# A hybrid encoder block on eight cores: the first value piece used behind the fourth tile of x, keys and queries of group A normed apart, y sums by contiguous adds

## The chip, the cores and the metric

The kernel runs as one program on the 8 cores of one Trainium2 chip. Each core has TensorE (matmuls), VectorE, ScalarE, GpSimd, a queue of SyncE that issues DMAs, and 16 DMA engines. The metric is the device time in microseconds of the slowest core. The kernel before takes 190.41 us, the median of 3 runs (189.73 to 190.83). All views below are of core 2, the slowest of the profiled execution.

## The reference, cut to what matters

```python
def hybrid_layer(x, ...):                       # x: (1, 512, 1024) float32, two requests
    h = rms_norm(x, norm_attn_g)
    proj = h @ w_in                             # 1024 x 2304
    # group A: 8 query heads of 64, 2 key/value heads, global attention
    qa = rope_2d_axial(rms_norm(qa, q_norm_g), s)
    ka = rope_2d_axial(rms_norm(ka, k_norm_g), s)
    ya = global_gqa_attention(qa, ka, va)
    # group B: 8 heads, window of 8 grid rows x 16 columns around each token, learned bias
    yb = neighbourhood_attention(qb, kb, vb, nat_rel_bias, rows)
    y = concatenate([rms_norm(ya, out_norm_a_g), rms_norm(yb, out_norm_b_g)])
    x = x + y @ w_out                           # 1024 x 1024
    u = square(relu(rms_norm(x, norm_mlp_g) @ w_up))   # 1024 x 4096
    return x + u @ w_down                       # 4096 x 1024
# and a final rms_norm over 1024 columns
```

## The kernel before

Two requests of 512 tokens are cut into quarters: each core computes the 128 tokens of its quarter to the end. It needs A's keys and values of all 512 tokens, and B's keys and values of a window of 256 tokens, so those are computed on every core. All weights stream through every core in pieces of 512 KB, 128 rows by 1024 columns of float32 (the 8 tiles of x come together with A's key and value columns, 384 KB each).

A float32 product is made of three passes of a shorter format: an operand is split into a high part and the low remainder, and the product is high by high, high by low and low by high. ScalarE makes the high part of each weight piece (its `split(n)`, L888 and L890), VectorE the low part, the raw piece less the high one (L1116 and L1119), and TensorE runs the passes: L556 for keys and values of A over the tiles of x, L576 (high) and L583 (low) for the query and key pieces, `three` (L536 to L538) for everything behind them. Pieces have numbers, and all three engines go through them in the order of these numbers, because the semaphores `hi_split`, `lo_ready` and `w_used` count pieces. The DMAs are issued in the same order from SyncE's queue (`load_piece`, L497), into a ring of 13 raw slots and some extra ones; a piece waits until the piece that held its slot has been used.

Piece numbers before: 0 to 7 the tiles of x with A's key and value columns; 8 to 19 the query and key pieces, A's four query pieces (`QA_PIECE`) among B's eight (`QK_PIECE`); 20 to 23 B's values, each piece with two blocks of rows (`IN_V`); 24 to 31 w_out (`OUT`); then four quarters each of w_up and w_down.

The order on each engine is written out by hand, one block function for each engine, and every engine takes its instructions strictly in that order. On TensorE: a warm-up of 8 matmuls on ones, the x tiles, the query and key pieces, the first two value blocks (`values_in`), the turn of B's queries and keys (`turn`, transposes by an identity matrix), then scores of B's units 0 to 3 and A's units 4 to 7, the turns of the probabilities (`turn_probs`), the values products, the output products of B and of A, the turn of the residual, and the MLP. The value blocks 2 to 7 stand between these steps, as work for TensorE while the others prepare. VectorE adds the bias and takes the row maxima (`row_maxes`, L1245 for B, L1238 for A), ScalarE takes the exponentials (`exponents`, L975 and L979); the turned probabilities are copied from PSUM by one or the other (`keep_turned`, even numbers by ScalarE at L991, odd ones by VectorE at L1258). `prep_high` and `prep_low` make the two parts of turned queries and keys. A's queries and keys are normed per head (`hss`, `hrms`, `hr`) and rotated on VectorE and GpSimd before the turn. Behind A's values the squares of y are summed over four blocks of 128 columns (`sum_squares`, a reduction over a strided view, L1282), turned into row sums by TensorE (`mean_square`, L695), and the roots (`root_y`, L1004) scale the output products on their way into the residual x (L1340 for B, L1355 for A), which TensorE turns for the MLP (`turn_x1`, L795).

## Time and profile before

| what | us |
|---|---|
| median of 3 runs (range) | 190.41 (189.73 to 190.83) |
| the profiled execution, its own time | 189.38 |
| its span, first to last instruction of core 2 | 187.6 |
| spans of the 8 cores | 186.7 to 187.6 |
| TensorE busy | 178.7 (95%) |
| VectorE busy | 157.8 (84%) |
| ScalarE busy | 146.9 (78%) |
| mean granted clock of TensorE, by core | 0.990 to 0.998 |
| moved from HBM | 51.85 MB, 279 GB/s over the span |

The span is what a core's instructions take; the time of an execution has some 1.8 us around it. Starts in the timelines are us from the span's start. A row's second figure is its duration; since a matmul's end overlaps the next one's start, the step from one start to the next says more of TensorE than durations do. In brackets stands how long the engine was idle ahead of the row and what released it.

### The profile page before, as it was taken

What the parts mean: (1) busy time and instruction counts of PE and PEld (TensorE: products, weight loads), DVE (VectorE), ACT (ScalarE), POOL (GpSimd) and SP (SyncE); (2) the same over time, 40 slices, a digit from 0 to 9 for tenths busy, and PEclk for the clock granted to TensorE, in tenths of its full rate; (3) what the DMA queues carried; (4) which work ended last, traced back from release to release, by engine and by line L of the source; (5) the groups of instructions that cost most, each with busy time, mean ns of one, the idle gap of its engine ahead of it and who ended that gap; (6) DMA issues with size and microseconds to landing.
All of it is one profiled execution on the core that took longest, in us unless ns stands there. A gap on an engine that the chain in (4) does not pass through costs nothing.

```text
span 187.6 us, 2745 instructions; the slowest of 8 cores (186.7 to 187.6 us)
## 1 busy us (share of the span) xinstructions
PE 178.7 (95%) x984; PEld 147.5 (79%) x984; DVE 157.8 (84%) x211; ACT 146.9 (78%) x224; POOL 4.2 (2%) x10
## 2 busy tenths in 40 slices
PE   7899999999989999999999999999999999999980
PEld 7799788878758668788878888888888888888880
DVE  0478986699979998989899999999959998599532
ACT  3689649879579889897699999997899787995112
POOL 0000000030000000000000000000000000000130
PEclk9999999999999999999999999999999999999999
DMA  6899999999999999759999999999999999960003
GB/s 148 236 299 311 315 328 310 308 328 299 324 333 312 316 322 354 283 144 268 347 335 346 316 295 321 367 330 316 286 319 377 325 339 339 335 260 1 3 0 112
DMA packets 16302, 52.56 MB, mean 280 GB/s; under 512 B 1824, under 2 KB 2208, under 8 KB 16288
## 3 DMA queue, kind: packets, MB, share of 16 engines
q1 hardware_dynamic: 16000, 52.12, 86.7%
q10 hardware_dynamic: 288, 0.27, 0.4%
q8 instruction: 8, 0.13, 0.3%
q14 instruction: 6, 0.05, 0.1%
HBM read 51.85 MB, written 0.52 MB: 279 GB/s over the span
## 4 chain that ended last, share of the span: by engine, by line
PE 62%; DMA 15%; ACT 9%; DVE 8%; issue 3%; SPq 1%; ACTq 0%
PE ps L536 18%; PE ps L538 18%; PE ps L537 18%; DMA w_raw<-w_out 10%; DMA w_raw<-xkv 5%; PE ps L576 4%; PE ps L583 2%; PE ps L819 2%; ACT probs L975 2%; DVE negmax L1238 1%; ACT x_hi L907 1%; SPq L497 1%; DVE w_lo L1116 1%; DVE w_lo L1119 1%; DVE turned L1258 1%
## 5 line engine op out<-in xcount | busy, mean ns | idle before, releaser
L1119 DVE TENSOR_TENSOR w_lo<-w_raw,w_hi 128x1024 fp32r<-128x1024 f32 (+1 forms) x58 | 63.1, 1116 | 4.0 <-ACT w_hi L890 3.2
L890 ACT CAST w_hi<-w_raw 128x1024 fp32r<-128x1024 f32 (+1 forms) x58 | 54.6, 969 | 7.5 <-PE ps L538 4.1
L1119 DVE TENSOR_TENSOR late_lo<-late_raw,w_hi 128x1024 fp32r<-128x1024 f32 x24 | 27.9, 1219 | 4.2 <-ACT w_hi L890 4.0
L536 PE MATMUL ps<-w_hi,uT_hi 128*128 128x512 f32 (+1 forms) x72 | 26.7, 371 | 0.0
L538 PE MATMUL ps<-w_hi,uT_lo 128*128 128x512 f32 (+1 forms) x72 | 26.4, 367 | 0.0
L890 ACT CAST w_hi<-late_raw 128x1024 fp32r<-128x1024 f32 x24 | 24.4, 1059 | 2.3 <-PE ps L538 2.1
L536 PE MATMUL ps<-w_hi,x1T_hi 128*128 128x512 f32 x64 | 25.2, 394 | 0.0
L538 PE MATMUL ps<-w_hi,x1T_lo 128*128 128x512 f32 x64 | 25.0, 390 | 0.0
L537 PE MATMUL ps<-w_lo,x1T_hi 128*128 128x512 f32 x42 | 16.3, 389 | 0.0
L537 PE MATMUL ps<-late_lo,uT_hi 128*128 128x512 f32 (+1 forms) x44 | 15.9, 362 | 0.0
L538 PEld LDWEIGHTS ps<-w_hi,uT_lo 128*128 128x128 f32 x72 | 13.5, 188 | 2.4
L536 PEld LDWEIGHTS ps<-w_hi,uT_hi 128*128 128x128 f32 x72 | 13.5, 188 | 2.3
L536 PEld LDWEIGHTS ps<-w_hi,x1T_hi 128*128 128x128 f32 x64 | 12.0, 188 | 2.7 <-DVE early_lo L1119 0.2
L538 PEld LDWEIGHTS ps<-w_hi,x1T_lo 128*128 128x128 f32 x64 | 12.0, 188 | 2.6
L1135 DVE SCALAR_TENSOR_TENSOR x_lo<-w_raw,norm_gain_sb,x_hi 128x512 fp32r<-128x512 f32 x8 | 6.0, 751 | 8.8 <-ACT x_hi L907 8.8
L888 ACT ACTIVATE w_hi<-w_raw,tables 128x1024 fp32r<-128x1024 f32 x8 | 9.2, 1151 | 3.7 <-issue 3.2
L537 PE MATMUL ps<-w_lo,uT_hi 128*128 128x512 f32 (+1 forms) x28 | 10.5, 374 | 0.0
L1116 DVE SCALAR_TENSOR_TENSOR w_lo<-w_raw,tables,w_hi 128x1024 fp32r<-128x1024 f32 x8 | 10.1, 1272 | 0.3 <-ACT w_hi L888 0.3
L576 PE MATMUL ps<-w_hi,x_hi 128*128 128x512 f32 x32 | 10.0, 394 | 0.0
L583 PE MATMUL ps<-w_lo,x_hi 128*128 128x512 f32 x32 | 9.5, 398 | 0.5 <-DVE w_lo L1119 0.5
L576 PE MATMUL ps<-w_hi,x_lo 128*128 128x512 f32 x32 | 9.9, 390 | 0.0
L537 PEld LDWEIGHTS ps<-late_lo,uT_hi 128*128 128x128 f32 x44 | 8.3, 188 | 1.4
(154 smaller groups left out, 331.8 us busy)
## 6 DMA issues: line engine op xcount, KB each, us to landing
w_raw<-w_up SPq DMA_DIRECT2D x21, 512.0 KB, 18.3
late_raw<-w_down SPq DMA_DIRECT2D x19, 512.0 KB, 14.2
w_raw<-w_in SPq DMA_DIRECT2D x16, 512.0 KB, 16.0
w_raw<-w_down SPq DMA_DIRECT2D x13, 512.0 KB, 16.4
w_raw<-w_out SPq DMA_DIRECT2D x8, 512.0 KB, 20.3
w_raw<-xkv SPq DMA_DIRECT2D x8, 384.0 KB, 9.0
early_raw<-w_up SPq DMA_DIRECT2D x6, 512.0 KB, 16.0
late_raw<-w_up SPq DMA_DIRECT2D x5, 512.0 KB, 10.7
```

What stands on the lines that cost most here:

```text
L536: nc.tensor.matmul(out, a_hi, b_hi, start=first, stop=False, skip_group_check=shared)
L537: nc.tensor.matmul(out, a_hi, b_lo, start=False, stop=False, skip_group_check=shared)
L538: return nc.tensor.matmul(out, a_lo, b_hi, start=False, stop=last, skip_group_check=shared)
L576: nc.tensor.matmul(ps[bank][:, :], x[:, k, tok(t)], hi(n)[:, c0:c0 + BANK], start=first and x is x_hi, stop=False)
L583: mm = nc.tensor.matmul(ps[bank][:, :], x_hi[:, k, tok(t)], lo(n)[:, c0:c0 + BANK], start=False, stop=last)
L819: mm = nc.tensor.transpose(ps[UT_BANKS[h]][:, j * P:(j + 1) * P], u[:, c % 2, (4 * h + j) * P:(4 * h + j + 1) * P], ident[:, :])
L888: ins = nc.scalar.mul(hi(n), raw(n), out_row_gain(n))
L890: ins = nc.scalar.copy(hi(n), raw(n))
L975: nc.scalar.activation(probs[:, b % P_SLOTS, unit % 2 * WIN:(unit % 2 + 1) * WIN], sB[:, unit % SB_SLOTS, :], ACT.Exp, bias=negmax[:, col] ...
L1116: ins = nc.vector.scalar_tensor_tensor(lo(n), raw(n), out_row_gain(n), hi(n).bitcast(F32), ALU.mult, ALU.subtract)
L1119: ins = nc.vector.tensor_tensor(lo(n), raw(n), hi(n).bitcast(F32), ALU.subtract)
L1135: nc.vector.scalar_tensor_tensor(x_lo[:, k, :], x_raw(k), x_gain(k), x_hi[:, k, :].bitcast(F32), ALU.mult, ALU.subtract).then_inc(x_lo_rea ...
```

## The change

The diff has six parts.

1. The first value piece (two blocks, 512 KB) gets number 4 and stands behind the fourth tile of x in every order: DMA queue, both splits, and TensorE, where `first_values` runs its 12 matmuls between the fourth and fifth tile. The query and key pieces get an order in which A's last query piece stands behind B's last. SyncE issues the rotation tables ahead of A's last query piece and the identity behind it.
2. The warm-up has 11 matmuls instead of 8 and another bank.
3. A's keys are normed, rotated, turned and split apart from A's queries, and ahead of them.
4. On VectorE the low part of the last value piece moves behind the first row maxima, and that of the second w_out piece behind the low parts of A's keys and queries. On ScalarE the load of the Exp table moves from ahead of B's scaling to just ahead of the last value piece's split, and the copy 11 of turned probabilities moves from VectorE to ScalarE.
5. The value blocks on TensorE move forward by one step each: three stand ahead of B's turn (two of them in the x phase), the last one ahead of A's turn. The turn of probabilities 2 stands ahead of A's first scores, `scale_rows` ahead of the third values product of each group, B's mean square behind B's last output product.
6. The strided sum of y's squares becomes two adds, of 256 and then 128 columns, with a semaphore between them.

```diff
-QK_PIECE = [DT, DT + 2, DT + 4, DT + 6, DT + 8, DT + 9, DT + 10, DT + 11]
-QA_PIECE = [DT + 1, DT + 3, DT + 5, DT + 7]
-IN_V = 2 * DT + QA_PIECES
-V_PIECES = DT // 2
-OUT = IN_V + V_PIECES
+KV_PIECE = [0, 1, 2, 3, 5, 6, 7, 8]
+V_PIECE = [4, 21, 22, 23]
+QK_PIECE = [9, 10, 11, 12, 14, 16, 18, 19]
+QA_PIECE = [13, 15, 17, 20]
+OUT = 2 * DT + 2 * QA_PIECES
...
-WARM_UP = 8
+WARM_UP = 11
...
-PREP_QB, PREP_KB0, PREP_KB1, PREP_QA, PREP_KA = range(5)
+PREP_QB, PREP_KB0, PREP_KB1, PREP_KA, PREP_QA = range(5)
...
-            for n in range(IN_KV, IN_V):
+            for n in range(0, QA_PIECE[3]):
                 load_piece(n)
             sp.dma_start(tables[:, :], tables_c).then_inc(tables_landed, 16)
+            load_piece(QA_PIECE[3])
             sp.dma_start(ident[:, :], ident_c).then_inc(ident_landed, 16)
-            load_piece(IN_V)
-            load_piece(IN_V + 1)
+            load_piece(V_PIECE[1])
...
+            def first_values():
+                n = V_PIECE[0]
+                halves = [(k, tuple((VB_BANKS[t], t, k * V_COLS) for t in range(2))) for k in range(2)]
+                for k, outs in halves:
+                    high_passes(n, k, outs, k == 0)
+                for k, outs in halves:
+                    mm = low_pass(n, k, outs, False)
+                mm.then_inc(w_used, 1)
...
-            for i in range(QA_PIECES):
-                project_qk(i)
+            for k in range(4):
+                project_x(k)
+            first_values()
+            for k in range(4, DT):
+                project_x(k)
+            for k in range(3):
+                project_qk(k)
+            mean_squares_x()
+            project_qk(3)
+            pe.wait_ge(x_rms_ready, 1)
+            for i in range(3):
                 project_qa(i)
-                if i == 1:
-                    mean_squares_x()
-            for k in range(QA_PIECES, DT):
-                project_qk(k)
+                project_qk(4 + i)
+            project_qk(7)
+            project_qa(3)
...
-            values_in(0)
-            values_in(1)
+            values_in(2)
             pe.wait_ge(ident_landed, 16)
             pe.wait_ge(qkb_ready, 3)
             turn(PREP_QB, lambda j: qkb[:, 0, j * P:(j + 1) * P])
             for prep in (PREP_KB0, PREP_KB1):
                 turn(prep, lambda j: qkb[:, 1 + j % 2, (2 * (prep - PREP_KB0) + j // 2) * P:
                                          (2 * (prep - PREP_KB0) + j // 2 + 1) * P])
-            values_in(2)
             values_in(3)
+            values_in(4)
             pe.wait_ge(prep_lo, PREP_KB0 + 1)
             scores(0)
-            values_in(4)
+            values_in(5)
             scores(1)
-            values_in(5)
+            values_in(6)
             pe.wait_ge(prep_lo, PREP_KB1 + 1)
             pe.wait_ge(max_ready, 2)
             scores(2)
             turn_probs(0)
-            values_in(6)
+            values_in(7)
             pe.wait_ge(max_ready, 4)
+            pe.wait_ge(keys_turned, 1)
+            turn(PREP_KA, lambda j: pj_kv[:, j * KV:j * KV + KVH * HD])
             pe.wait_ge(queries_turned, 1)
             turn(PREP_QA, lambda j: pj_q[:, j * P:(j + 1) * P])
-            pe.wait_ge(keys_turned, 1)
-            turn(PREP_KA, lambda j: pj_kv[:, j * KV:j * KV + KVH * HD])
             turn_probs(1)
-            values_in(7)
 
             pe.wait_ge(max_ready, 6)
             scores(3)
-            pe.wait_ge(prep_lo, PREP_KA + 1)
+            turn_probs(2)
+            pe.wait_ge(prep_lo, PREP_QA + 1)
             scores(4)
-            turn_probs(2)
             values_b(0)
...
+            scale_rows(GRP_B)
             values_b(2)
-            scale_rows(GRP_B)
             values_b(3)
...
+            scale_rows(GRP_A)
             values_a(2)
-            scale_rows(GRP_A)
             values_a(3)
             out_b(0)
             out_b(1)
             out_b(2)
+            out_b(3)
             mean_square(GRP_B)
-            out_b(3)
             mean_square(GRP_A)
...
+                if k == 3:
+                    split(V_PIECE[0])
...
             exponents(2)
+            prep_high(PREP_KA, kT_hi[:, :])
             prep_high(PREP_QA, qT_hi[:, :, :].rearrange("p j q -> p (j q)"))
-            prep_high(PREP_KA, kT_hi[:, :])
...
             keep_turned(10)
+            keep_turned(11)
             split(OUT + 5)
...
+            def sum_keys():
+                dve.wait_ge(head_sq_ready, 1)
+                nc.vector.reduce_sum(hss[:, AH:], rt[:, 0, AH * HD:].rearrange("p (h d) -> p h d", d=HD),
+                                     AX_X).then_inc(hss_ready, 1)
...
+            sum_queries()
             prep_low(PREP_QB, flat(qbT_lo[:, :, :]), flat(qbT_hi[:, :, :]))
             for i, prep in enumerate((PREP_KB0, PREP_KB1)):
                 prep_low(prep, flat(kbT_lo[:, 2 * i:2 * i + 2, :]), flat(kbT_hi[:, 2 * i:2 * i + 2, :]))
-            split(IN_V + 3)
+            scale_queries()
...
-                nc.vector.reduce_sum(y_sum[:, g, :], square[:, g, :].rearrange("p (j q) -> p q j", j=4), AX_X).then_inc(
+                nc.vector.tensor_tensor(square[:, g, 0:2 * P], square[:, g, 0:2 * P], square[:, g, 2 * P:],
+                                        ALU.add).then_inc(y_half_sum, 1)
+                dve.wait_ge(y_half_sum, g + 1)
+                nc.vector.tensor_tensor(y_sum[:, g, :], square[:, g, 0:P], square[:, g, P:2 * P], ALU.add).then_inc(
                     y_sum_ready, 1)
...
             row_maxes(0)
+            split(V_PIECE[3])
             rotate_queries()
             add_query_parts()
             row_maxes(1)
             row_maxes(2)
             split(OUT)
+            prep_low(PREP_KA, kT_lo[:, :], kT_hi[:, :])
+            prep_low(PREP_QA, flat(qT_lo[:, :, :]), flat(qT_hi[:, :, :]))
             split(OUT + 1)
-            prep_low(PREP_QA, flat(qT_lo[:, :, :]), flat(qT_hi[:, :, :]))
-            prep_low(PREP_KA, kT_lo[:, :], kT_hi[:, :])
             keep_turned(1)
...
             yT_low(GRP_B)
-            split(OUT + 4)
-            keep_turned(11)
-            split(OUT + 5)
+            splits(OUT + 4, OUT + 6)
             scale_y(GRP_A)
```

How the instructions stand now is shown at three places. The first is VectorE from the low parts of B's first queries and keys (qbT_lo, kbT_lo) to the rotation of A's queries (rt from pj and the table tab_q); w_lo is the low part of a weight piece, sB the scores with the bias and their row maxima. Before:

```order
L1221 SCALAR_TENSOR_TENSOR qbT_lo<-ps,qbT_hi 128x512 [waits prep_hi]
L1223 TENSOR_TENSOR kbT_lo<-ps,kbT_hi 128x512 [waits prep_hi] x2
L1119 TENSOR_TENSOR w_lo<-w_raw,w_hi 128x1024 [waits hi_split]
L1245 ISA sB,negmax<-ps,biasm 128x256 [waits bias_landed0,scores_done]
L1245 ISA negmax 128x1
L1245 ISA sB,negmax<-ps,biasm 128x256 [waits scores_done]
L1245 ISA negmax 128x1
L1189 TENSOR_TENSOR rt<-pj,tab_q 128x512 [waits heads_scaled]
L1192 TENSOR_TENSOR rt<-pj,tab_q 128x16x16 x2
```

Now:

```order
L1193 TENSOR_REDUCE hss<-rt 128x8 [waits head_sq_ready]
L1259 SCALAR_TENSOR_TENSOR qbT_lo<-ps,qbT_hi 128x512 [waits prep_hi]
L1261 TENSOR_TENSOR kbT_lo<-ps,kbT_hi 128x512 [waits prep_hi] x2
L1205 RECIPROCAL hr<-hrms 128x8 [waits hrms_ready]
L1207 TENSOR_TENSOR pj<-pj,hr 128x512 [waits hr_ready]
L1284 ISA sB,negmax<-ps,biasm 128x256 [waits bias_landed0,scores_done]
L1284 ISA negmax 128x1
L1284 ISA sB,negmax<-ps,biasm 128x256 [waits scores_done]
L1284 ISA negmax 128x1
L1141 TENSOR_TENSOR w_lo<-w_raw,w_hi 128x1024 [waits hi_split]
L1223 TENSOR_TENSOR rt<-pj,tab_q 128x512 [waits heads_scaled]
```

The split of the last value piece (w_lo) has moved from ahead of the four rows of maxima to behind them; the sum (hss) and the scaling (hr) of A's queries have come into the stretch.

The second place is VectorE behind the third maxima, where the low parts of A's queries and keys (qT_lo, kT_lo) are made and probabilities 1 are copied (turned). Before:

```order
L1245 ISA sB,negmax<-ps,biasm 128x256 [waits probs_ready,scores_done]
L1245 ISA negmax 128x1
L1116 SCALAR_TENSOR_TENSOR w_lo<-w_raw,tables,w_hi 128x1024 [waits hi_split] x2
L1221 SCALAR_TENSOR_TENSOR qT_lo<-ps,qT_hi 128x512 [waits prep_hi]
L1223 TENSOR_TENSOR kT_lo<-ps,kT_hi 128x512 [waits prep_hi]
L1258 COPY turned<-ps 128x512 [waits probs_turned]
L1302 TENSOR_SCALAR vb<-ps,rstd 128x512 [waits w_used]
L1245 ISA sB,negmax<-ps,biasm 128x256 [waits probs_ready,scores_done]
```

Now:

```order
L1284 ISA sB,negmax<-ps,biasm 128x256 [waits probs_ready,scores_done]
L1284 ISA negmax 128x1
L1138 SCALAR_TENSOR_TENSOR w_lo<-w_raw,tables,w_hi 128x1024 [waits hi_split]
L1261 TENSOR_TENSOR kT_lo<-ps,kT_hi 128x512 [waits prep_hi]
L1259 SCALAR_TENSOR_TENSOR qT_lo<-ps,qT_hi 128x512 [waits prep_hi]
L1138 SCALAR_TENSOR_TENSOR w_lo<-w_raw,tables,w_hi 128x1024 [waits hi_split]
L1297 COPY turned<-ps 128x512 [waits probs_turned]
L1345 TENSOR_SCALAR vb<-ps,rstd 128x512 [waits w_used]
```

The pair of splits of the first two w_out pieces is torn: the second stands behind both low parts, and the keys' low part is ahead of the queries'.

The third place is ScalarE behind the last exponentials of A, where the high part of B's y (yT_hi) is made and the turned probabilities 10 and 11 are copied. Before:

```order
L991 COPY turned<-ps 128x512 [waits values_done,probs_turned]
L1009 CAST yT_hi<-y 128x512 [waits y_written]
L888 ACTIVATE w_hi<-w_raw,tables 128x1024 [waits w_used,w_landed2]
L991 COPY turned<-ps 128x512 [waits values_done,probs_turned]
L888 ACTIVATE w_hi<-w_raw,tables 128x1024 [waits w_used,w_landed3]
L995 COPY square<-ps 128x512 [waits scales_done]
L888 ACTIVATE w_hi<-w_raw,tables 128x1024 [waits w_used,w_landed4]
L1009 CAST yT_hi<-y 128x512 [waits y_written]
L999 ACTIVATE square<-y 128x512 [waits y_written] x2
```

Now:

```order
L1012 COPY turned<-ps 128x512 [waits values_done,probs_turned]
L1030 CAST yT_hi<-y 128x512 [waits y_written]
L907 ACTIVATE w_hi<-w_raw,tables 128x1024 [waits w_used,w_landed2]
L1012 COPY turned<-ps 128x512 [waits values_done,probs_turned] x2
L907 ACTIVATE w_hi<-w_raw,tables 128x1024 [waits w_used,w_landed3]
L1016 COPY square<-ps 128x512 [waits scales_done]
L907 ACTIVATE w_hi<-w_raw,tables 128x1024 [waits w_used,w_landed4]
L1030 CAST yT_hi<-y 128x512 [waits y_written]
L1020 ACTIVATE square<-y 128x512 [waits y_written] x2
```

A second copy stands behind the first, and every row below it is one copy further back on this engine.

## Rows read from the trace of the kernel before

**Rows 1.** The page's busy times of TensorE, and ScalarE's groups of high splits.

```profile
PE 178.7 (95%) x984; PEld 147.5 (79%) x984; DVE 157.8 (84%) x211; ACT 146.9 (78%) x224; POOL 4.2 (2%) x10
...
L890 ACT CAST w_hi<-w_raw 128x1024 fp32r<-128x1024 f32 (+1 forms) x58 | 54.6, 969 | 7.5 <-PE ps L538 4.1
...
L888 ACT ACTIVATE w_hi<-w_raw,tables 128x1024 fp32r<-128x1024 f32 x8 | 9.2, 1151 | 3.7 <-issue 3.2
```

**Rows 2.** Busy time by stretches: us, each engine (count), granted clock, DMA share, GB/s.

```profile
46.00:60.00 14.00, 13.32 (x81) 10.23 (x80) 12.71 (x30) 10.15 (x23) 0.00 (x0) 1.00 1.01 328
60.00:72.00 12.00, 12.00 (x110) 8.13 (x108) 11.96 (x23) 10.38 (x25) 0.00 (x0) 1.00 1.01 319
72.00:90.00 18.00, 17.83 (x129) 14.69 (x126) 16.64 (x26) 15.87 (x28) 0.00 (x0) 1.00 0.84 253
```

**Rows 3.** TensorE's waits: line, releaser, us in total, times, longest.

```profile
PE ps L556 <- ACT w_hi L890: 1.2, 2, 0.9
...
PE ps L652 <- ACT probs L975: 0.6, 1, 0.6
PE ps L583 <- DVE w_lo L1119: 0.5, 2, 0.3
PE ps L678 <- DVE turned L1258: 0.2, 1, 0.2
```

**Rows 4.** The chain that ended last, around the second w_out piece.

```profile
54.14 1.15 ACT w_hi L888
```

**Rows 5.** TensorE's timeline: start, us, line, operation, what released it.

```profile
1.03 3.78 PE L549 MATMUL ps<-ones 128*128 128x128 f32 x16 [1.03 <-POOL ones L1442]
...
13.62 0.71 PE L556 MATMUL ps<-w_hi,x_hi 128*128 128x256 f32 x4 [0.26 <-ACT w_hi L890]
...
44.78 0.39 PE L536 MATMUL ps<-w_hi,x_hi 128*128 128x512 f32 x1
...
46.14 1.47 PE L620 MATMUL ps<-ident,qkb 128*128 128x128 f32 x12
...
88.17 0.60 PE L795 MATMUL ps<-ident,x 128*128 128x128 f32 x4
...
89.98 0.39 PE L536 MATMUL ps<-w_hi,x1T_hi 128*128 128x512 f32 x1
```

**Rows 6.** ScalarE's timeline.

```profile
10.31 0.72 ACT L907 ACTIVATE x_hi<-w_raw,norm_gain_sb 128x512 fp32r<-128x512 f32 x1 [0.17 <-DMA w_raw<-xkv]
...
12.45 0.72 ACT L907 ACTIVATE x_hi<-w_raw,norm_gain_sb 128x512 fp32r<-128x512 f32 x1 [0.59 <-DMA w_raw<-xkv]
...
59.14 0.58 ACT L958 CAST kT_hi<-ps 128x512 fp32r<-128x512 f32 x1
...
81.58 1.28 ACT L1044 ACT_TABLE_LOAD   x1
```

**Rows 7.** VectorE's timeline.

```profile
50.20 1.22 DVE L1119 TENSOR_TENSOR w_lo<-w_raw,w_hi 128x1024 fp32r<-128x1024 f32 x1
...
52.62 0.76 DVE L1192 TENSOR_TENSOR rt<-pj,tab_q 128x256 f32<-128x256 f32 x2
...
54.02 0.42 DVE L1245 CUSTOM_DVE_ANT_0 sB<-ps,biasm 128x256 f32<-128x256 f32 x1
...
55.95 0.42 DVE L1245 CUSTOM_DVE_ANT_0 sB<-ps,biasm 128x256 f32<-128x256 f32 x1 [1.16 <-ACT probs L975]
...
56.77 2.48 DVE L1116 SCALAR_TENSOR_TENSOR w_lo<-w_raw,tables,w_hi 128x1024 fp32r<-128x1024 f32 x2
...
60.48 0.68 DVE L1258 COPY turned<-ps 128x512 f32<-128x512 f32 x1
...
80.53 2.05 DVE L1282 TENSOR_REDUCE y_sum<-square 128x128 f32<-128x512 f32 x2
...
84.21 0.17 DVE L1333 RECIPROCAL y_rstd<-y_rms 128x1 f32<-128x1 f32 x1 [0.44 <-ACT y_rms L1004]
...
87.06 0.88 DVE L1355 SCALAR_TENSOR_TENSOR x<-ps,y_rstd,x 128x256 f32<-128x256 f32 x2
```

More of the change, by code:

```diff
@@ L490, in load_piece @@
                     sp.wait_ge(w_used, AFTER[n])
-                if n >= RAW_SLOTS and SLOT[n] < DT and landings(n) == 2:
-                    sp.wait_ge(x_sq_ready, SLOT[n] + 1)
-                dst, src = w_raw[:, SLOT[n], 0:X_ROW] if n < DT else raw(n), piece(n)
+                held_before = [m for m in range(n) if SLOT[m] == SLOT[n]]
+                if held_before and held_before[-1] in KV_PIECE:
+                    sp.wait_ge(x_sq_ready, KV_PIECE.index(held_before[-1]) + 1)
+                dst, src = w_raw[:, SLOT[n], 0:X_ROW] if n in KV_PIECE else raw(n), piece(n)
                 if len(src.shape) == 3:
@@ L1291, in _ @@
             row_maxes(0)
+            split(V_PIECE[3])
             rotate_queries()
```

136 lines of the change are left out of this document (75 added, 61 removed).

## The prediction

> **What bounds the kernel now.** I read core 2, the slowest, first in the table of busy time: TensorE is busy for 178.7 of 187.6 us [rows 1], so little can be won except where it waits. The table by stretches shows what stands beside it: from 46 us the DMA engines are full (share 1.01), from 60 to 72 VectorE is as full as TensorE (11.96 of 12), and from 72 to 90 it is idle for 1.36 of 18 [rows 2]. The list of waits says where TensorE stands still: 1.2 us for the high halves of x tiles, of which 0.9 ahead of the first one, 0.6 for B's first softmax, 0.5 for two low halves, 0.2 for a VectorE copy of A's last turned probabilities; the MLP is not in it [rows 3]. Then come the chain that ended last and the timelines. The chain passes the landing of the second w_out piece, at 54.14 [rows 4], and goes from there through ScalarE and VectorE to that copy. So between 54 us and the output products a stream of weights and the two engines behind it set the pace. Two times are to be kept in mind: 46.14, where TensorE turns B's queries and keys, and 89.98, where the MLP begins [rows 5]. Behind 89.98 the change moves nothing, so its worth is the shift of that one start.
>
> **The change, part by part.**
>
> *TensorE up to B's turn.* Before, two blocks of the values (12 three-pass matmuls) stand ahead of the turn; now three do, two of them in the x phase. The extra block costs 44.78 to 46.14, +1.36 us [rows 5]. The work put forward fills three waits: 0.26 at 13.62 [rows 5] and the two for low halves, 0.5 together [rows 3]: -0.76. A new wait comes ahead of the first values, since their 512 KB land behind the fourth tile. ScalarE takes the fourth tile at 10.31 and the fifth, held by its landing, at 12.45 [rows 6]: 2.14 us for 384 KB, so 2.85 for 512 KB, landing at 13.2; a cast takes 0.97 [rows 1], so the high half is there at 14.1. TensorE is through with the fourth tile at 13.36 (13.62 less its wait [rows 5]): a wait of 0.8. At the other end, 512 KB at the 328 GB/s of a later stretch [rows 2] take 1.6 us, the half is there at 12.9 and nothing is waited for. I take 0.5, nearer to the row of the same phase. The turn comes +1.1 later (bounds +0.6 to +1.4). The longer filler, by the 3.78 us of the eight matmuls [rows 5], takes 1.4 us more and ends at 6.2 instead of 4.8, so of it 0.9 lie in the wait for the first tile and 0.5 push that tile back; both end in the wait for the first values, which covers them. Without that cover they would cost 0.5.
>
> *VectorE between the turn and A's scores.* Two value blocks stand between the turn and B's first scores as before, so the first row maxima, which ran right behind the split at 50.20, come at about 52.0, held now by TensorE, not at 51.3. The split of the last value piece (1.22 [rows 7]) now lies behind them, and the rotation of the queries behind that. Before, first maxima and rotation ended at 54.02, 2.7 us behind the start of the maxima; now it is 52.0 + 2.7 + 1.1 = 55.8: the second maxima are +1.8. The third were held for 1.16 by ScalarE until 55.95 [rows 7]; that slack takes most of it up, and they begin at about 56.5.
>
> The decisive edit follows. Before, VectorE ran the splits of the first two w_out pieces back to back (56.77, 2.48 for both), met the high parts of A's queries and keys, the last of which ScalarE made at 59.14, just as they came, and was at the copy of turned probabilities at 60.48 [rows 6, 7]. Now one split stands ahead, and it ends near 58.4. ScalarE cannot be earlier: the landing at 54.14 stays, as the stream in front of it is full [rows 2, 4], and the second unit's exponentials wait for maxima that come at 56.5 where they ran behind the first unit's at some 56.2; I put it 0.35 later. The keys' high part, now in the first place, is ready at about 59.4. VectorE idles for 1.0; the second split, whose high half has been there since 55.3 [rows 4], is queued behind the waiting instruction. Two low parts (0.6 each, from 59.25 to 60.48 [rows 7]) and the split (1.24) follow, and the copy comes at 61.8: +1.3. Bounds: +0.9 if ScalarE is not later at all, +1.8 if the whole shift of the second maxima goes through. From there VectorE has no gap up to 72 [rows 2], so +1.3 reaches A's last maxima.
>
> *The copy that TensorE waited for.* The last copy of A's turned probabilities goes from VectorE to ScalarE, where it stands right behind the copy before it (a ScalarE operation of that size takes 0.58 [rows 6]). On VectorE it stood behind several microseconds of other work, so +1.3 at the maxima does not arrive whole: I put the last values product +0.2 later than before. Bounds: -1.06 and +1.3. The first is TensorE by itself: the waits removed, 0.76 + 0.6 + 0.2 = 1.56 [rows 3, 5], less the new 0.5.
>
> *From the output products to the MLP.* VectorE has lost a copy here, yet the scaling of A's y stands behind the split of the sixth w_out piece, which needs ScalarE's cast, itself one copy later. ScalarE's chain (squares of y, a cast, a table load [rows 6], another cast, the root) is then +1.2. VectorE already waits 0.44 for that root, at 84.21, so it begins the residual at +1.2; from 84.21 to the end of A's half of the residual at 87.94 it is 3.7 [rows 7], while the turn on TensorE stood at 88.17 [rows 5] with 0.2 to spare. Shifted: ready at 89.1, TensorE there at 88.4, a wait of 0.7. I take 0.6; bounds 0 and 0.9. The mean square behind the last B product moves 0.1 us of TensorE and no wait.
>
> *The y sums.* Two strided sums take 2.05 together. Two adds over 256 columns took 0.76 [rows 7], 0.38 each; the second add of a group has half the columns, so a group costs 0.76 at most and 0.57 by columns, and both save 0.5 to 0.9. They stand ahead of the VectorE wait for the root, which ScalarE sets, so in the forecast they give nothing. The Trainium skill, VectorE: DVE Perf Modes, section "The DRAIN you can't avoid", speaks against splitting one operation: a flush of the pipeline follows each, and the next does not start before it. By it the two adds of a group run whole, at most twice 0.42, and the saving shrinks to 0.4; no run here shows which.
>
> *Edits costed at nothing.* The separate norms of keys and queries add a root, a reciprocal and a sum, each no longer than half the sum they replace, on engines that wait there for landings. The Exp table load goes in front of the last value split, into an idle 3.2 us of ScalarE (the group of w_out casts [rows 1]). A table load takes 1.28 [rows 6]; if the cover fails, so much falls on that split and on VectorE behind it.
>
> Sum: +0.2 + 0.6 = +0.8 at 89.98, and so at the end. The profiled execution took 189.38, 1.03 under the median of the runs shown; it would become 190.2, and the median 190.41 + 0.8 = **191.2**. About 0.95 us (0.5%) is what a measurement of this kernel can tell from no change.
>
> **The rivals.**
>
> *TensorE alone decides (faster).* If ScalarE has the keys' high part by 58.4, VectorE does not idle and its copy at 60.5 is on time; the copy taken off it covers the rest. The place is VectorE's first low part of A's keys, the point is 58.4, the price the bound above: -1.06, 189.35. For it: the waits that the work put forward fills are all in the list. Against it: the same work of ScalarE was done half a microsecond ahead of 59.14 before [rows 6], at 58.6, and none of it is shorter.
>
> *The whole delay goes through (slower).* If the last copy finds ScalarE as late as VectorE, the output products start about 0.9 later, and the residual adds 0.7: +1.6, 192.0. It decides from 0.9 at the output products on. For it: VectorE has no slack from 60 to 72 [rows 2]. Against it: the copy has left that engine.
>
> *The delay is absorbed (no change).* Of 72 to 90 us VectorE is idle for 1.36 [rows 2]; with 0.6 for the copy and 0.7 for the sums, the delay of 1.3 can be gone by the residual if ScalarE's root is not held as well. Only +0.2 is left, 190.6; if the sums save 0.4 by the page's rule, 190.9.
>
> **How the numbers follow.** Forecast 0.45, its own range +0.3 to +1.4 (190.7 to 191.8), of which 0.28 lies within 0.5% and 0.17 above. Faster rival 0.17. Whole delay 0.20. Absorbed 0.14, within 0.5%. The remaining 0.04, slower, is for a late first value piece or an uncovered table load. Faster 0.17, same 0.42, slower 0.41. The range goes from the faster rival, 189.4, to the whole delay with the upper bound of 0.9 at the residual and some room, 192.3.
>
> **What would show it.** B's turn at 47.2; a wait of up to 0.8 before the first values; VectorE idle from 58.4 to 59.4 ahead of the keys' low part, and its copy at 61.8; the wait for the last copy gone or moved to ScalarE's line; a new TensorE wait of about 0.6 before the residual's turn; the MLP at 90.8. The prediction is wrong if TensorE reaches the output products earlier than before, or if that copy of VectorE stands at 60.5 or earlier.

## The result, and the profile after

The changed kernel takes 192.06 us, the median of 6 runs (191.47 to 192.32), against 189.71 (189.57 to 190.83) for the kernel before in as many: a ratio of 1.0123, with a 95% interval of 1.0097 to 1.0150. It is slower, by 2.35 us, where +0.8 was forecast. Ratios, here and below, compare executions in the chip's faster state alone; medians are of all.

| | before | after |
|---|---|---|
| core 2: B's turn starts | 46.14 | 48.49 |
| core 2: output products start | 78.01 | 79.69 |
| core 2: MLP starts | 89.98 | 92.12 |
| mean of 8 cores: B's turn starts | 46.23 | 47.84 |
| mean of 8 cores: first product of B's values starts | 61.89 | 63.88 |
| mean of 8 cores: output products start | 77.25 | 79.27 |
| mean of 8 cores: MLP starts | 89.24 | 91.65 |
| core 2: span | 187.6 | 189.8 |
| slowest core's span | 187.6 (core 2) | 190.2 (core 7) |

The first view is the list of TensorE's waits of the changed kernel, core 2, to be laid beside [rows 3]; the columns are the same.

```profile
PE ps L687 <- DVE vb L1345: 1.6, 1, 1.6
PE ps L562 <- ACT w_hi L909: 1.3, 2, 1.0
PE ps L542 <- DVE w_lo L1141: 1.1, 1, 1.1
PE ps L571 <- ACT w_hi L909: 1.0, 1, 1.0
PE ps L555 <- POOL ones L1483: 1.0, 1, 1.0
PE ps L675 <- ACT turned L1012: 0.4, 1, 0.4
```

Three waits of [rows 3] are gone: the one for low halves of query pieces, the one for B's first softmax, the one for VectorE's last copy. Those for high halves of x tiles (L562) add up to 1.3, for 1.2 before: the 0.26 ahead of the fifth tile has gone and 0.29 ahead of the second has come. Four others have come: 1.0 for the first value piece's high half (L571), 1.1 for the low half of the second value piece (L542), 1.6 for B's values (vb, L687), 0.4 for a copy of ScalarE. On all 8 cores the second is 1.1 to 1.3 and the third 1.6; the first differs, from nothing to 1.1, 0.5 by the mean. The next fence is TensorE's timeline of the same core and tells where they stand.

```profile
14.46 0.73 PE L571 MATMUL ps<-w_hi,x_hi 128*128 128x512 f32 x2 [1.04 <-ACT w_hi L909]
...
46.97 0.50 PE L542 MATMUL ps<-w_hi,x_hi 128*128 128x512 f32 x1 [1.06 <-DVE w_lo L1141]
...
48.49 1.47 PE L643 MATMUL ps<-ident,qkb 128*128 128x128 f32 x12
...
64.53 0.66 PE L687 MATMUL ps<-turned,vb 128*64 128x128 f32 x8 [1.57 <-DVE vb L1345]
...
79.69 0.50 PE L542 MATMUL ps<-w_hi,yT_hi 128*128 128x512 f32 x1
...
90.07 0.83 PE L814 MATMUL ps<-ident,x 128*128 128x128 f32 x4
...
92.12 0.39 PE L542 MATMUL ps<-w_hi,x1T_hi 128*128 128x512 f32 x1
```

Against [rows 5], B's turn is +2.35 late, of which 1.06 is the wait at 46.97, one value block ahead of it. That figure belongs to one core of one execution each: by the mean of the 8 cores the turn is 1.6 late, and in u_pair and n_sums below, which are the changed kernel up to the turn, it stands at 46.75 to 48.13. The residual's turn is +1.90, the MLP +2.14; the span grew by 2.2, so nothing behind the MLP's start changed. VectorE's timeline of the changed kernel shows who made TensorE wait at 46.97 and at 64.53.

```profile
43.15 1.22 DVE L1141 TENSOR_TENSOR w_lo<-w_raw,w_hi 128x1024 fp32r<-128x1024 f32 x1
44.29 0.68 DVE L1212 TENSOR_TENSOR rt<-pj,tab_k 128x512 f32<-128x512 f32 x1
44.89 0.89 DVE L1216 TENSOR_TENSOR rt<-pj,tab_k 128x128 f32<-128x128 f32 x4
45.70 1.22 DVE L1141 TENSOR_TENSOR w_lo<-w_raw,w_hi 128x1024 fp32r<-128x1024 f32 x1
...
53.29 0.42 DVE L1284 CUSTOM_DVE_ANT_0 sB<-ps,biasm 128x256 f32<-128x256 f32 x1 [0.82 <-PE ps L661]
...
60.64 0.69 DVE L1261 TENSOR_TENSOR kT_lo<-ps,kT_hi 128x512 fp32r<-128x512 f32 x1 [0.86 <-ACT kT_hi L975]
61.25 0.68 DVE L1259 SCALAR_TENSOR_TENSOR qT_lo<-ps,qT_hi 128x512 fp32r<-128x512 f32 x1
61.85 1.27 DVE L1138 SCALAR_TENSOR_TENSOR w_lo<-w_raw,tables,w_hi 128x1024 fp32r<-128x1024 f32 x1
63.04 0.68 DVE L1297 COPY turned<-ps 128x512 f32<-128x512 f32 x1
63.64 0.74 DVE L1345 TENSOR_SCALAR vb<-ps,rstd 128x512 f32<-128x512 f32 x1
```

The split that TensorE needs at 46.97 is the row at 45.70. Ahead of it VectorE rotates A's keys (44.29 to 45.70), which TensorE turns at 59.38. The torn pair is there as forecast: VectorE idles for 0.86 at the keys' low part, and the second w_out split (61.85) stands ahead of the copy (63.04, forecast 61.8) and of vb, for which TensorE waits. The first row maxima now stand at 53.29 and waited 0.82 for TensorE: by then VectorE had no work left to hide a late turn with. In the kernel before, on the same core, these are the rows of the first maxima, of vb, and of TensorE's first product of B's values, which waits for nothing:

```profile
51.33 0.42 DVE L1245 CUSTOM_DVE_ANT_0 sB<-ps,biasm 128x256 f32<-128x256 f32 x1
...
61.08 0.74 DVE L1302 TENSOR_SCALAR vb<-ps,rstd 128x512 f32<-128x512 f32 x1
...
62.65 0.66 PE L664 MATMUL ps<-turned,vb 128*64 128x128 f32 x8
```

One thing in [rows 3 and 4] was core 2's alone. From B's turn to the copy of probabilities 1 the kernel before takes 13.4 on the seven other cores and 14.34 on core 2, which is also the only one with a wait for B's first softmax. The changed kernel takes 14.55 to 14.56 on all eight. So behind the turn the change costs 1.15 up to that copy on seven cores, and core 2 shows only 0.2 of it.

### The profile page after: what moved, and what is told of

The parts are those of the page before. It is cut to its first block, busy times and chain, and to the rows that moved or that the text cites. A ratio compares the mean times of both kernels' runs of the same rounds, so it can differ in the third digit from the quotient of the medians.

```text
span 190.2 us, 2762 instructions; the slowest of 8 cores (188.5 to 190.2 us)
## 1 busy us (share of the span) xinstructions
PE 179.7 (94%) x990; PEld 149.0 (78%) x990; DVE 157.2 (83%) x214; ACT 147.1 (77%) x226; POOL 4.4 (2%) x10
## 4 chain that ended last, share of the span: by engine, by line
PE 75%; DVE 9%; DMA 6%; ACT 5%; issue 2%; SPq 1%; ACTq 0%
PE ps L542 18%; PE ps L544 18%; PE ps L543 18%; DMA w_raw<-w_in 6%; DVE w_lo L1141 4%; PE ps L571 3%; PE ps L562 3%; PE ps L675 3%; PE ps L701 2%; PE ps L838 2%; ACT w_hi L909 2%; PE ps L578 2%; PE ps L687 1%; ACT probs L996 1%; PE ps L657 1%
## 5 line engine op out<-in xcount | busy, mean ns | idle before, releaser
L542 PE MATMUL ps<-w_hi,uT_hi 128*128 128x512 f32 (+1 forms) x72 | 26.7, 371 | 0.0
L542 PE MATMUL ps<-w_hi,x1T_hi 128*128 128x512 f32 x64 | 25.2, 394 | 0.0
L542 PEld LDWEIGHTS ps<-w_hi,uT_hi 128*128 128x128 f32 x72 | 13.5, 188 | 2.3
L542 PEld LDWEIGHTS ps<-w_hi,x1T_hi 128*128 128x128 f32 x64 | 12.0, 188 | 2.7 <-DVE early_lo L1141 0.2
L571 PE MATMUL ps<-w_hi,x_hi 128*128 128x512 f32 x36 | 11.3, 395 | 1.1 <-ACT w_hi L909 1.1
L571 PE MATMUL ps<-w_hi,x_lo 128*128 128x512 f32 x36 | 11.1, 390 | 0.0
L578 PE MATMUL ps<-w_lo,x_hi 128*128 128x512 f32 x36 | 10.3, 389 | 0.0
L543 PEld LDWEIGHTS ps<-w_lo,x1T_hi 128*128 128x128 f32 x42 | 7.9, 188 | 1.6
```

The lines of the kernel that those rows point to most:

```text
L542: nc.tensor.matmul(out, a_hi, b_hi, start=first, stop=False, skip_group_check=shared)
L543: nc.tensor.matmul(out, a_hi, b_lo, start=False, stop=False, skip_group_check=shared)
L571: nc.tensor.matmul(ps[bank][:, :], x[:, k, tok(t)], hi(n)[:, c0:c0 + BANK], start=first and x is x_hi, stop=False)
L578: mm = nc.tensor.matmul(ps[bank][:, :], x_hi[:, k, tok(t)], lo(n)[:, c0:c0 + BANK], start=False, stop=last)
```

## The experiments

Two theories stood against each other. LATE TURN: the time is lost ahead of B's turn, and everything behind moves with it. TORN PAIR: the order behind the third maxima loses it, as the prediction had it. All runs are timed against the kernel before.

| run | ratio to before | 95% interval | median, us |
|---|---|---|---|
| changed kernel | 1.0123 | 1.0097 to 1.0150 | 192.06 |
| u_values | 1.0086 | 1.0055 to 1.0117 | 190.37 |
| u_pair | 1.0069 | 1.0043 to 1.0096 | 190.13 |
| u_keys | 1.0101 | 1.0046 to 1.0156 | 190.24 |
| u_all3 | 1.0040 | 1.0003 to 1.0077 | 189.07 |
| n_sums | 1.0123 | 1.0092 to 1.0153 | 191.39 |
| n_copy | 1.0147 | 1.0116 to 1.0178 | 191.91 |
| n_warm | 1.0138 | 1.0106 to 1.0170 | 191.70 |
| all_plus | 0.9980 | 0.9965 to 0.9994 | 188.42 |
| b_block | 1.0058 | 1.0036 to 1.0081 | 190.12 |
| plus_vb | 0.9948 | 0.9927 to 0.9969 | 187.92 |
| plus_vb_3 | 0.9932 | 0.9905 to 0.9958 | 187.73 |
| b_late | 1.0011 | 0.9987 to 1.0035 | 189.02 |

The kernel before had medians of 188.8 to 188.9 in the runs of this table behind the first row, and 189.71 in that of the changed kernel; so runs are compared by their ratios, of which 0.001 is 0.19 us.

### u_values: the third value block behind the turn again

```diff
-            values_in(2)
             pe.wait_ge(ident_landed, 16)
...
+            values_in(2)
             values_in(3)
-            values_in(4)
```

(and each later block one step back.)

> The changed kernel with the third value block behind B's turn again (two blocks ahead of it, as before the change); all else as changed. Theory LATE TURN (the time is lost ahead of B's turn, where TensorE waits 1.06 us for the low half of the second value piece, and everything behind it moves with it): the turn falls from 48.5 to about 45.9, TensorE's wait of 1.57 for vb shrinks, and the time falls by 1.0 to 2.0 us against the changed kernel's 192.1, to 190.1 to 191.1. Theory TORN PAIR (VectorE's order behind the third maxima costs it, as the prediction had it): the turn moves but the copy on VectorE stays near 63, and the time falls by less than 0.5.

Measured: 1.0086, some 0.7 us below the changed kernel, between the two theories' numbers; the intervals overlap. On the cores other than core 2 (which waited 3.9 for the scaled queries in the profiled execution) the turn came at 45.07 to 46.59, and TensorE's wait for vb shrank to 0.3 to 0.9. A wait of 0.7 to 1.5 for the scaled queries (qkb) came instead, ahead of the turn. From the turn to VectorE's copy these cores take 14.6 to 15.2, where the changed kernel takes 14.55. So part of what the earlier turn gives is lost again on VectorE: the late turn is part of the loss, not all of it.

### u_pair: both w_out splits back to back again

```diff
             split(OUT)
+            split(OUT + 1)
             prep_low(PREP_KA, kT_lo[:, :], kT_hi[:, :])
             prep_low(PREP_QA, flat(qT_lo[:, :, :]), flat(qT_hi[:, :, :]))
-            split(OUT + 1)
```

> The changed kernel with the split of the second w_out piece again ahead of the low parts of A's keys and queries on VectorE; all else as changed. TORN PAIR: VectorE's idle 0.86 ahead of the keys' low part is used by the split, the copy of probabilities 1 comes 1.2 to 1.3 earlier, and the time falls by 1.2 or more. LATE TURN: only the idle 0.86 comes back, 0.6 to 0.9 at vb, and the time falls by 0.9 at most, since the maxima are still held by a turn at 48.5.

Measured: 1.0069, 1.0 us below the changed kernel, between the two theories' numbers (0.9 at most, 1.2 or more). VectorE's timeline on core 2, where B's turn stands at 46.98:

```profile
57.00 2.48 DVE L1138 SCALAR_TENSOR_TENSOR w_lo<-w_raw,tables,w_hi 128x1024 fp32r<-128x1024 f32 x2
59.39 0.69 DVE L1261 TENSOR_TENSOR kT_lo<-ps,kT_hi 128x512 fp32r<-128x512 f32 x1
59.99 0.69 DVE L1259 SCALAR_TENSOR_TENSOR qT_lo<-ps,qT_hi 128x512 fp32r<-128x512 f32 x1
60.59 0.68 DVE L1297 COPY turned<-ps 128x512 f32<-128x512 f32 x1
```

The idle time ahead of the keys' low part is gone, and from the turn to the copy it is 13.61 (60.59 less 46.98) where the changed kernel takes 14.55. That is the pair's own price, 0.9, and it is the same on all 8 cores. TensorE's wait for vb fell with it from 1.6 to 0.4 on every core. The wait of 1.1 to 1.3 ahead of the turn is still there in this kernel.

### u_keys: the second value piece split ahead of the keys' rotation

```diff
-            rotate_keys()
             split(V_PIECE[1])
+            rotate_keys()
             add_key_parts()
```

> The changed kernel with the split of the second value piece ahead of the rotation of A's keys on VectorE; all else as changed. LATE TURN: the wait of 1.06 ahead of the third value block goes, the turn falls to 47.4, and the time falls by 0.6 to 1.1. TORN PAIR: the turn moves, the time falls by less than 0.3.

Measured: 1.0101, 0.4 below the changed kernel with an interval that holds both theories: by its time it tells nothing. (Three of its four executions took 190.1 to 190.3, 0.9 below the changed kernel's ratio; the fourth took 192.2.) TensorE's waits on core 2 tell that the edit did what it says:

```profile
PE ps L687 <- DVE vb L1345: 1.6, 1, 1.6
PE ps L555 <- POOL ones L1483: 1.0, 1, 1.0
PE ps L675 <- ACT turned L1012: 0.4, 1, 0.4
PE ps L571 <- ACT w_hi L909: 0.3, 1, 0.3
PE ps L562 <- ACT w_hi L909: 0.3, 1, 0.3
```

The 1.1 for the low half is not in it, nor on any other core, and nothing else was moved to remove it. So the wait ahead of the turn was VectorE's order, not a landing. The 1.6 for vb stayed on all 8 cores: TensorE came earlier and VectorE with it.

### u_all3: all three

```diff
-            rotate_keys()
             split(V_PIECE[1])
+            rotate_keys()
...
+            split(OUT + 1)
             prep_low(PREP_KA, kT_lo[:, :], kT_hi[:, :])
...
-            values_in(2)
             pe.wait_ge(ident_landed, 16)
```

> All three of the edits before in one kernel (third value block behind the turn, both w_out splits back to back, second value piece split ahead of the rotation). LATE TURN: what is left of the change is its fillers and shorter sums; the time falls by 1.8 to 2.8 against the changed kernel and comes out within 0.5 of the kernel before. TORN PAIR: the same as the run with the pair alone, within 0.4.

Measured: 1.0040, 1.6 us below the changed kernel, less than LATE TURN had and more than the pair alone, though the intervals of the two overlap. By the medians (189.07 against 188.8) it is 2.1 below, which LATE TURN had; two executions of 191.0 and 191.4 pull the ratio up. TORN PAIR by itself falls. LATE TURN, which left the pair 0.6 to 0.9, is at its edge in u_pair. The edits are worth 0.7, 1.0 and 0.4 apart and 1.6 to 2.1 together, and no core waits for vb any more: both mechanisms are real, and what they cost adds up as far as these runs can tell. What is left, 0.75 us by the ratio and 0.3 by the medians, is looked for below.

### b_block: the late turn alone, in the kernel before

```diff
             values_in(1)
+            values_in(2)
...
-            values_in(2)
             values_in(3)
+            values_in(4)
             pe.wait_ge(prep_lo, PREP_KB0 + 1)
             scores(0)
```

(and each later block one step forward.)

> The kernel before with one edit: every value block on TensorE one step earlier, so that the third stands ahead of B's turn and none behind A's turn. The low half that it needs is there in time, so no wait comes with it and the turn moves by the 1.36 us of a block, to about 47.5. LATE TURN: VectorE, full from B's turn on, passes on what its first maxima lose, 0.5 to 1.2 us slower than before. Rival, EQUAL WORK: the same matmuls in another order on the fullest engine, and the block behind A's turn is saved: within 0.3 us of before or faster.

Measured: 1.0058, 1.1 us slower, at the upper end of LATE TURN; EQUAL WORK falls. The same matmuls, on an engine that is busy 95% of the time, cost 1.1 us when six of them go from behind A's turn to ahead of B's. TensorE's waits on core 2 say where it comes back:

```profile
PE ps L634 <- DVE kT_lo L1223: 0.6, 1, 0.6
PE ps L678 <- DVE turned L1258: 0.4, 1, 0.4
```

The first stands where the block was taken away: TensorE reaches A's scores and VectorE has not made the keys' low part. All 8 cores show both. From B's turn to the output products TensorE takes 30.8, as the kernel before does on seven cores (30.9), with six matmuls fewer: VectorE's work sets that time, and the late turn goes through whole. The block behind A's turn was cover.

### n_sums, n_copy, n_warm: the steps costed at nothing or as a help

```diff
-                nc.vector.tensor_tensor(square[:, g, 0:2 * P], square[:, g, 0:2 * P], square[:, g, 2 * P:],
-                                        ALU.add).then_inc(y_half_sum, 1)
-                dve.wait_ge(y_half_sum, g + 1)
-                nc.vector.tensor_tensor(y_sum[:, g, :], square[:, g, 0:P], square[:, g, P:2 * P], ALU.add).then_inc(
+                nc.vector.reduce_sum(y_sum[:, g, :], square[:, g, :].rearrange("p (j q) -> p q j", j=4), AX_X).then_inc(
```

> The changed kernel with the strided sums of y's squares again in place of the two adds; all else as changed. By the prediction's step the sums lie ahead of a VectorE wait for ScalarE's root (1.08 us in the changed kernel) and are worth nothing: within 0.4 us of the changed kernel, VectorE's wait for the root shrinking from 1.1 to about 0.5. Rival: the sums are on the path to the root, then 0.6 slower.

Measured: 1.0123, the changed kernel's own ratio. VectorE's timeline of the changed kernel, then that of n_sums, both of core 2:

```profile
83.03 0.42 DVE L1321 TENSOR_TENSOR square<-square 128x256 f32<-128x256 f32 x1
83.49 0.29 DVE L1324 TENSOR_TENSOR y_sum<-square 128x128 f32<-128x128 f32 x1
83.70 0.42 DVE L1321 TENSOR_TENSOR square<-square 128x256 f32<-128x256 f32 x1
84.15 0.29 DVE L1324 TENSOR_TENSOR y_sum<-square 128x128 f32<-128x128 f32 x1
84.36 1.28 DVE L1138 SCALAR_TENSOR_TENSOR w_lo<-w_raw,tables,w_hi 128x1024 fp32r<-128x1024 f32 x1
86.72 0.17 DVE L1374 RECIPROCAL y_rstd<-y_rms 128x1 f32<-128x1 f32 x1 [1.08 <-ACT y_rms L1025]
```

```profile
81.36 2.06 DVE L1321 TENSOR_REDUCE y_sum<-square 128x128 f32<-128x512 f32 x2
83.34 1.27 DVE L1138 SCALAR_TENSOR_TENSOR w_lo<-w_raw,tables,w_hi 128x1024 fp32r<-128x1024 f32 x1
85.05 0.16 DVE L1371 RECIPROCAL y_rstd<-y_rms 128x1 f32<-128x1 f32 x1 [0.43 <-ACT y_rms L1025]
```

The adds take 1.33 where the sums take 1.98, and the 0.65 saved is waited for two rows later: 1.08 against 0.43.

```diff
             keep_turned(10)
-            keep_turned(11)
```

(on ScalarE; on VectorE it stands between the splits of the fifth and sixth w_out piece again.)

> The changed kernel with the last copy of A's turned probabilities on VectorE again, behind the split of the fifth w_out piece. By the prediction's step the move to ScalarE takes it off the delayed engine: TensorE's last values products wait 0.4 to 0.8 for it, the output products come that much later, and the time grows by 0.2 to 0.6, less what ScalarE's root gains by a copy less (0.47). Rival: the move was a loss, since ScalarE's chain to the root sets the residual; then 0.3 to 0.5 faster.

Measured: 1.0147, 0.45 above the changed kernel, as the step had it, though the intervals overlap. TensorE's waits show 0.6 for that copy, of VectorE's making. From the output products to the MLP the kernel takes 12.0 again, as before the change, where the changed kernel takes 12.4: the residual paid for the copy's move to ScalarE.

```profile
PE ps L698 <- DVE turned L1293: 0.6, 1, 0.6
```

```diff
-WARM_UP = 11
+WARM_UP = 8
```

> The changed kernel with 8 warm-up matmuls instead of 11. By the prediction's step the longer filler ends in the wait for the first value piece and is worth nothing either way: within 0.4 us of the changed kernel. Rival: the x phase is faster with the longer filler, then 0.5 to 1.5 slower without it.

Measured: 1.0138, within 0.3 of the changed kernel, so the longer filler is worth nothing that these runs can tell. Its 11 matmuls took 4.64 on core 2 of the changed kernel, not the 5.2 worked out. With 8 matmuls of filler the first two passes of the first tile of x step by 0.55 on five cores and by 0.99 on three; with 11, in the changed kernel, by 0.7 or more on five.

### all_plus: the three undone, and two waits behind them removed

```diff
-            splits(20, 23)
+            splits(20, 22)
...
                 nc.scalar.mul(qkb[:, i, :], ps[bank][:, :], rstd[:, t:t + 1]).then_inc(qkb_ready, 1)
+            split(22)
...
-            splits(OUT + 4, OUT + 6)
+            split(OUT + 4)
             scale_y(GRP_A)
+            split(OUT + 5)
```

> The changed kernel with the three edits undone that cost it (third value block behind the turn, both w_out splits back to back, second value piece split ahead of the keys' rotation), and two new ones: ScalarE scales B's queries and keys ahead of its split of the third value piece, and VectorE scales A's y ahead of the sixth w_out piece's split. LATE TURN and TORN PAIR together: TensorE's wait of 0.7 for the scaled queries goes and the residual's turn comes 0.4 earlier, so 0.3 to 0.9 faster than with the three undone alone, 187.7 to 188.6 where the kernel before has 188.3. If VectorE, full from 42 to 62 us, sets the pace, the first of the two is worth nothing and only 0.2 to 0.5 come.

Measured: 0.9980 with its interval below 1, 1.1 below u_all3 by the ratios and 0.8 by the medians, where 0.3 to 0.9 and 0.2 to 0.5 were expected. The wait for the scaled queries stayed at 0.7 on every core, so that edit missed: ScalarE began to scale when TensorE ended B's last query piece, and its three operations take 1.84 against TensorE's 1.36 of A's last piece. What went is VectorE's wait for the root: 1.1 on every core in u_all3, none in all_plus. From the residual's turn to the MLP TensorE took 1.82 again, as before, instead of 2.06.

### plus_vb, plus_vb_3, b_late: is VectorE the bound?

plus_vb is all_plus with one operation moved:

```diff
             nc.scalar.mul(vb[:, 0, :], ps[VB_BANKS[0]][:, :], rstd[:, 0:1]).then_inc(vb_ready, 1)
+            nc.scalar.mul(vb[:, 1, :], ps[VB_BANKS[1]][:, :], rstd[:, 1:2]).then_inc(vb_ready, 1)
...
-            dve.wait_ge(w_used, OUT)
-            nc.vector.tensor_scalar(vb[:, 1, :], ps[VB_BANKS[1]][:, :], rstd[:, 1:2], None, ALU.mult).then_inc(
-                vb_ready, 1)
```

> The kernel all_plus with the scaling of the second half of B's values on ScalarE instead of VectorE (0.66 us of VectorE in a stretch where it is full, into ScalarE's idle 1.1 us there). If VectorE sets the pace from the turn to A's last maxima, 0.4 to 0.7 us faster than all_plus. If TensorE does, within 0.2.

Measured: 0.9948, 0.6 below all_plus, as it was expected if VectorE sets the pace; the two intervals just touch. From B's turn to the output products the kernel takes 30.64 by the mean of the cores, all_plus 31.07: of the 0.66 us taken from VectorE, 0.4 is seen there.

plus_vb_3 differs from it by the place of the blocks:

```diff
+            values_in(2)
             pe.wait_ge(ident_landed, 16)
...
-            values_in(2)
             values_in(3)
+            values_in(4)
```

> As plus_vb, but with the third value block ahead of B's turn as in the changed kernel, which fills TensorE's wait of 0.7 for the scaled queries. If VectorE sets the pace, the turn comes 0.7 later and the time is 0.3 to 0.7 above plus_vb. If TensorE does, the wait of 0.7 is saved and it is 0.2 to 0.7 below plus_vb.

Measured: 0.9932, the fastest of all, 1.3 us below the kernel before; against plus_vb the intervals overlap, so which place of the third block is better stays open. The 0.3 to 0.7 above plus_vb, which was expected if VectorE still sets the pace, did not come. Its TensorE waits on core 2:

```profile
PE ps L571 <- ACT w_hi L909: 0.9, 1, 0.9
PE ps L562 <- ACT w_hi L909: 0.7, 2, 0.4
PE ps L657 <- DVE qT_lo L1261: 0.3, 1, 0.3
PE ps L687 <- ACT vb L1045: 0.2, 1, 0.2
```

Beside the warm-up nothing is left but the x phase and 0.5 us. The third block ahead of the turn, with the low half there in time and VectorE relieved, is no loss that these runs can tell. The parts of the change that were not undone by themselves (A's keys apart from the queries, the place of the table load, the order of the query pieces) are in this kernel too.

b_late takes the kernel before and only the edits behind B's turn: the copy 11 and the second half of vb on ScalarE, the two adds, A's y scaled ahead of the sixth w_out split.

```diff
             keep_turned(10)
+            keep_turned(11)
...
             split(OUT + 4)
-            keep_turned(11)
-            split(OUT + 5)
             scale_y(GRP_A)
+            split(OUT + 5)
```

> The kernel before with only edits behind B's turn: the last copy of A's turned probabilities and the second half of B's values on ScalarE, the y sums by two adds, A's y scaled ahead of the sixth w_out split. VectorE loses 0.66 us in its full stretch and 0.6 at the copy that TensorE waited for: 0.3 to 0.9 us faster than before. If the gain of all_plus came from the first value piece in the x phase instead, within 0.3 of before.

Measured: 1.0011, no change: the expectation of 0.3 to 0.9 faster missed. Three things are seen. From B's turn to the first product of B's values it takes 15.5, as the kernel before does on seven cores, and neither waits for vb: in the old order TensorE comes there late enough, so relieving VectorE of vb buys nothing. The copy gives 0.23 (15.13 against 15.36 from there to the output products); in the step from the output products to the residual's turn it lost 0.42 (10.58 against 10.16 on core 2). And its waits in the x and query phases are still the old order's: a mean of 1.8 us over the 8 cores, as in the kernel before (1.9) and b_block (1.9), where the eleven kernels with the first value piece put forward have 0.8 to 1.8, 1.2 by the mean. So the first value piece does fill waits there, some 0.7 us; in plus_vb the wait of 0.7 for the scaled queries stands against it, and the turn comes at 45.4 as in b_late. How much of plus_vb's gain is whose was not taken apart.

## Why the prediction was right in direction and wrong in size

*TensorE up to B's turn, +1.1 (bounds to +1.4): measured +2.35 on core 2, +1.6 by the mean of the cores. This step failed.* The block's 1.36 and the wait for the first values were in it (0.5 taken, 0.8 as the upper end; 1.04 measured on core 2, its cast beginning at 13.36 where a landing at 13.2 was worked out, and 0.5 by the mean of the cores). What was not in it is the 1.06 at 46.97, 1.1 to 1.3 on all cores. The step asked when the pieces land, and not which low half the extra block needs and what stands ahead of it on VectorE: the rotation of A's keys, 1.4 us. On u_keys that wait is gone with nothing else moved.

*VectorE's order, +1.3 at the copy: right in kind and place, and late by what the turn was late.* Idle 0.86 for 1.0; the copy at 63.04, +2.56 in all. Counted from B's turn, 14.6 was forecast (61.8 less 47.2) and 14.55 measured, on all cores. u_pair puts the price of the torn pair itself at 0.9 to 1.0. The landing at 54.14, by which ScalarE was to be held, delayed that copy on core 2 alone and in that execution; in the changed kernel both w_out casts of core 2 begin at 53.23 and run without a break, and it is the exponentials, waiting for maxima, that hold the keys' high part.

*The copy that TensorE waited for, +0.2 at the output products: measured +1.68 on core 2, +2.0 by the mean. This failed as well.* The last copy was on time on ScalarE, as n_copy confirms; but TensorE had been stopped earlier. The value block that stood behind A's turn is gone, so TensorE reaches B's first values product 14.5 after B's turn, not 15.5 as on seven cores before (14.46 on core 2, its start less its wait), and it needs vb, which VectorE makes right behind the copy at 63.04. The prediction carried the delay to A's last maxima along VectorE, and did not ask what TensorE needs from VectorE on the way. Before, on core 2, that product stood at 62.65 with vb made at 61.08 to 61.82. In u_pair, where VectorE gets to vb 0.9 earlier, the wait is 0.4.

*The residual, +0.6: measured +0.46* (2.14 less 1.68), of the size forecast: VectorE's wait for the root grew from 0.44 [rows 7] to 1.08. It does not show as the one wait of about 0.6 that was to be seen: half of it lies ahead of the residual's turn (10.38 for 10.16 from the output products), half within and behind it (2.05 for 1.81 up to the MLP). n_copy and all_plus have neither.

*The sums* are worth nothing, as forecast. The measured saving, 0.65 for two groups, lies within the 0.5 to 0.9 worked out from rows, above the 0.4. The second add of a group begins 0.46 after the first, whose length is 0.42. The two operations of [rows 7] that the prediction took for adds are multiplications by the table; they are as wide, do not depend on each other, and take 0.42 each and 0.76 together, so the second starts some 0.34 behind the first. The Trainium skill (VectorE: DVE Perf Modes, "The DRAIN you can't avoid") has the next operation start only when the pipeline of the one before is empty, and adds that one which is not held starts earlier. The dependent pair agrees with the first of these, the independent pair with the second.

*The rivals.* TensorE alone did not decide. The delay was not absorbed. The whole delay's condition, 0.9 at the output products, was met; its mechanism was not, since ScalarE had the last copy on time and the loss was made at the turn and at vb. That its 192.0 is so near to 192.06 is luck. It is luck as well that the time lies in the range given: the range reached 1.9 above the 190.41 it started from and the shift is 2.35, but the kernel before came out at 189.71 over six executions.

## What to carry to other kernels

Work pulled forward brings its operands' due times with it: for each block that goes ahead, look up the last operand it needs, the engine that makes it, and what stands ahead of that in its queue. When a delay is carried along one full engine, list on the way every hand-over to the bound engine, not the last alone; here the first of them, vb, decided. Work that covers another engine's lateness, like the value block behind A's turn, is missed when it moves: 1.1 us in b_block for the same matmuls. And before a sum is built on one core's rows, look whether the other cores show them: here the wait for B's first softmax, and the 0.9 that was lost up to the copy behind the landing at 54.14, were core 2's alone.

## What the runs showed of the hardware that was not expected

On core 7, the slowest of the profiled execution, the granted clock of TensorE fell behind the wait for vb. The view is the table by stretches of the changed kernel, core 7, columns as in [rows 2]; the wait is the second fence's row.

```profile
60.00:62.00 2.00, 1.98 (x19) 1.44 (x19) 1.50 (x3) 2.00 (x4) 0.00 (x0) 1.00 1.01 293
62.00:64.00 2.00, 0.80 (x6) 0.32 (x6) 2.00 (x3) 0.57 (x1) 0.00 (x0) 1.00 1.01 299
64.00:66.00 2.00, 1.62 (x14) 1.25 (x14) 2.00 (x7) 1.39 (x5) 0.00 (x0) 0.76 0.96 297
66.00:68.00 2.00, 2.00 (x12) 1.15 (x10) 1.71 (x4) 2.00 (x6) 0.00 (x0) 0.50 1.01 322
68.00:70.00 2.00, 2.00 (x18) 1.19 (x14) 2.00 (x5) 1.22 (x3) 0.00 (x0) 0.89 1.02 340
```

```profile
64.38 0.66 PE L687 MATMUL ps<-turned,vb 128*64 128x128 f32 x8 [1.58 <-DVE vb L1345]
...
67.56 1.07 PE L687 MATMUL ps<-turned,vb 128*64 128x128 f32 x8
```

TensorE is idle for 1.58 us, works on, and then a stretch stands at 0.50, the lower of the clock's two levels (1.2 for 2.4 GHz); the same eight matmuls take 1.07 there and 0.66 at full clock. From the first values product to the output products core 7 took 16.07, core 2, whose clock stayed at 1.00, 15.16: 0.9 us, on the core that sets the time. From there to the MLP it took 12.18 for 12.43, so 0.25 of that came back. It is not every core: in the five kernels whose vb wait is 1.6 (the changed one, u_keys, n_sums, n_copy, n_warm) the mean granted clock from 58 to 76 us was 0.91 on 8 of 40 cores, and 1.00 on the others. In the nine kernels without that wait it was 1.00 on all 72. The slowest of eight cores counts: in the profiled execution core 7's span was 190.2 and the longest of a core without the drop 189.8, so it cost 0.4 there. Part of what u_pair and u_values gave back may be this; how much was not measured apart. Why one core drops and another with the same wait does not is open.
